# Start-up loads and bias tables, bf16 sample masks, and the order of two heads' matmuls in a two-layer hybrid decoder step

## The diff under test

The one-hots and the two small tables of the start (`oh`, `relx`, `vrows`) move from the room of the split weights to that of `cz`, which the mixer uses later. ScalarE and GpSimd no longer wait for the eight start-up tiles and the sample bias. Each of the five row tiles of x gets its own room and semaphore, and all five loads are issued directly behind the constants. The bias matmuls write other PSUM banks. The sample mask is written as bf16 and multiplied by a bf16 selection matrix, where both were fp32. In the prompt output of a tile the loop over key blocks is outside and that over the two heads inside.

```diff
@@ places in SBUF
-        yst, yout = at("yst", [P, 2, D], r_cat), at("yout", [P, 4, D], r_cat)
+        yst, yout = at("yst", [P, 4, D], r_cat), at("yout", [P, 4, D], r_cat)
-        oh = at("oh", [P, LS + NTP], r_whi)
+        oh, relx, vrows = at("oh", [P, LS + NTP], r_cz), at("relx", [P, P], r_cz + 6720), at("vrows", [P, P], r_cz + 7232)
+        row_of_b = at("row_of_b", [32, 2 * P], region(512), BF16)
+        mask_s = at("mask_s", [32, LS], r_cat + 4 * TOK * 4, BF16)
@@ sync
             def x_rows(t):
-                if t >= 2:
-                    sp.wait_ge(tiles, t - 1)
...
-                sp.dma_start(yst[0:rows_of(t), t % 2, :], src).then_inc(s_xrow[t % 2], 16)
+                sp.dma_start(yst[:, t, :] if t < 4 else yst_s[:, :], src).then_inc(s_xrow[t], 16)
 
             sp.dma_start(cst[:, :], a['consts']).then_inc(s_cst, 16)
-            x_rows(0)
-            x_rows(1)
+            for t in range(5):
+                x_rows(t)
...
-            for t in range(2, 5):
-                x_rows(t)
@@ scalar
             act.wait_ge(tiles, 7)
-            act.activation(tp_sb[:, 0:512], ps[0:NH, 4, :], ACT.Copy, scale=1 / SCALE).then_inc(tp_done, 1)
+            act.activation(tp_sb[:, 0:512], ps[0:NH, 3, :], ACT.Copy, scale=1 / SCALE).then_inc(tp_done, 1)
...
-            act.wait_ge(zeroed, 4)
-            act.wait_ge(tiles, T_START)
@@ gpsimd
-            pool.wait_ge(tiles, T_START)
@@ vector
-            dve.tensor_scalar(bias_s[:, :].rearrange("p (a b) -> p a b", a=3), ps[:, 0:3, 0:LT], 1 / SCALE, None, ALU.mult).then_inc(zeroed, 1)
+            dve.tensor_scalar(bias_s[:, :].rearrange("p (a b) -> p a b", a=3), ps[:, 4:7, 0:LT], 1 / SCALE, None, ALU.mult).then_inc(zeroed, 1)
+            dve.tensor_copy(row_of_b[:, :], C('row_of', 32)).then_inc(mask_b_done, 1)
...
-                dve.tensor_scalar(work_s[:, :], work_s[:, :], TAKEN / 2, NEG, ALU.is_gt, ALU.mult).then_inc(masks_done, 1)
+                dve.tensor_scalar(mask_s[:, :], work_s[:, :], TAKEN / 2, NEG, ALU.is_gt, ALU.mult).then_inc(masks_done, 1)
@@ tensor
-                pe.wait_ge(s_xrow[t % 2], 16 * (t // 2 + 1))
+                pe.wait_ge(s_xrow[t], 16)
...
-            pe.wait_ge(x_updates, 3)
+            pe.wait_ge(x_updates, 4)
...
-            pe.wait_ge(x_updates, 5)
-            pe.wait_ge(zeroed, 3)
             pe.wait_ge(relx_done, 1 + DT)
...
-                        pe.matmul(ps[:, bank, 0:t1 - t0], C('row_of', 32, P, P * g), work_s[:, t0:t1], start=True, stop=False)
+                        pe.matmul(ps[:, bank, 0:t1 - t0], row_of_b[:, P * g:P * (g + 1)], mask_s[:, t0:t1], start=True, stop=False)
...
-                    for e in range(2):
-                        h = 2 * (m % 4) + e
-                        for kb in range(m // 4 + 1):
+                    for kb in range(m // 4 + 1):
+                        for e in range(2):
+                            h = 2 * (m % 4) + e
                             ins = pe.matmul(ps[64 * e:64 * e + 64, 6, 0:P], vn[:, kb, HD * h:HD * (h + 1)], pTp[:, e, P * kb:P * (kb + 1)],
                                             start=kb == 0, stop=kb == m // 4)
```

More of the change, by code:

```diff
@@ L199, in trunk @@
         v_sb = at("v_sb", [P, 4, TOK], r_sg)
-        yout_s = at("yout_s", [DB * DT, D], r_sg)
+        yout_s, yst_s = at("yout_s", [DB * DT, D], r_sg), at("yst_s", [DB * DT, D], r_sg)
         probs = at("probs", [P, 2, 2, SEQ], r_sg)
@@ L260, in trunk @@
         sstat = at("sstat", [P, 2, 6], region(48))
+        row_of_b = at("row_of_b", [32, 2 * P], region(512), BF16)
+        mask_s = at("mask_s", [32, LS], r_cat + 4 * TOK * 4, BF16)
         ident_b, mask_b[0] = at("ident_b", [P, P], region(256), BF16), at("mask0", [P, P], region(256), BF16)
         rel_sb = at("rel_sb", [P, NH], region(32))
-        relx = at("relx", [P, P], r_wlo + 4096)
         epsb = at("epsb", [P, 1], region(32))
         pt_sb = at("pt_sb", [1, DB * NPG], region(DB * NPG * 4), I32)
-        vrows = at("vrows", [P, P], r_wlo + 8192)
         srow = at("srow", [P, 2, WC], r_vn + 4096)
@@ L300, in trunk @@
         s_in, s_oh, s_scr, rows_copied = sem("start_loads"), sem("onehots_loaded"), sem("bias_scratch"), sem("bias_rows_copied")
-        s_xrow = [sem("xrow0"), sem("xrow1")]
+        s_xrow = [sem(f"xrow{t}") for t in range(5)]
         zeroed, relx_done, tp_done = sem("zeroed"), sem("relx_done"), sem("tp_done")
@@ L693, in _ @@
             act.wait_ge(tiles, 7)
-            act.activation(tp_sb[:, 0:512], ps[0:NH, 4, :], ACT.Copy, scale=1 / SCALE).then_inc(tp_done, 1)
-            act.activation(tp_sb[:, 512:NTP], ps[0:NH, 5, 0:NTP - 512], ACT.Copy, scale=1 / SCALE).then_inc(tp_done, 1)
+            act.activation(tp_sb[:, 0:512], ps[0:NH, 3, :], ACT.Copy, scale=1 / SCALE).then_inc(tp_done, 1)
+            act.activation(tp_sb[:, 512:NTP], ps[0:NH, 7, 0:NTP - 512], ACT.Copy, scale=1 / SCALE).then_inc(tp_done, 1)
             act.wait_ge(tp_done, 2)
             act.dma_start(a['scratch'][:, 0:ROWS, :], tp_sb[:, :].unsqueeze(1).to_broadcast([NH, ROWS, NTP])).then_inc(s_scr, 16)
-            act.wait_ge(zeroed, 4)
-            act.wait_ge(tiles, T_START)
             with act.Fori(0, DEPTH) as l:
@@ L1450, in _ @@
                 for c in range(KC):
-                    ins = pe.transpose(ps[:, 2 * (t % 4) + c // 4, P * (c % 4):P * (c % 4) + r], yst[0:r, t % 2, c * P:(c + 1) * P], ident[0:r, 0:r])
+                    ins = pe.transpose(ps[:, 2 * (t % 4) + c // 4, P * (c % 4):P * (c % 4) + r], (yst[:, t, c * P:(c + 1) * P] if t < 4 else yst_s[:, c * P:(c + 1) * P]), ident[0:r, 0:r])
                 ins.then_inc(tiles, 1)
@@ L1457, in _ @@
             pe.wait_ge(s_oh, 16 * (DT + 1))
-            pe.wait_ge(x_updates, 3)
-            pe.matmul(ps[0:NH, 4, :], rel_sb[0:32, :], oh[0:32, LS:LS + 512], start=True, stop=True)
-            pe.matmul(ps[0:NH, 5, 0:NTP - 512], rel_sb[0:32, :], oh[0:32, LS + 512:LS + NTP], start=True, stop=True).then_inc(tiles, 1)
-            pe.wait_ge(x_updates, 5)
-            pe.wait_ge(zeroed, 3)
+            pe.wait_ge(x_updates, 4)
+            pe.matmul(ps[0:NH, 3, :], rel_sb[0:32, :], oh[0:32, LS:LS + 512], start=True, stop=True)
+            pe.matmul(ps[0:NH, 7, 0:NTP - 512], rel_sb[0:32, :], oh[0:32, LS + 512:LS + NTP], start=True, stop=True).then_inc(tiles, 1)
             pe.wait_ge(relx_done, 1 + DT)
             for b in range(3):
-                ins = pe.matmul(ps[:, b, 0:LT], relx[:, :], oh[:, LT * b:LT * (b + 1)], start=True, stop=True)
+                ins = pe.matmul(ps[:, 4 + b, 0:LT], relx[:, :], oh[:, LT * b:LT * (b + 1)], start=True, stop=True)
             ins.then_inc(tiles, 1)
@@ L1702, in prompt_logits @@
                     if m == 0:
-                        hold(pe, "pe", mask_b_done, 2 + (l + 1) * (QB - 1))
+                        hold(pe, "pe", mask_b_done, 3 + (l + 1) * (QB - 1))
                     for e in range(2):
```

## The computation

```python
for l in range(DEPTH):                       # DEPTH = 2, D_MODEL = 1024, D_FF = 2816
    x = x + 0.5 * swiglu(rmsnorm(x, norm_ffn1[l]), gate1[l], up1[l], down1[l])
    h = rmsnorm(x, norm_mix[l]); z = h @ w_in[l]
    y_conv = short_conv(z); y_pool = multi_pool(z)
    y_attn = sparse_attention(z)             # 8 heads of 64
    x = x + concat(y_conv, y_pool, y_attn) @ w_o[l]
    x = x + 0.5 * swiglu(rmsnorm(x, norm_ffn2[l]), gate2[l], up2[l], down2[l])
y = rmsnorm(x, norm_final)

def sparse_attention(q, k, v, qi, wi, ki):
    s = sum over 8 index heads of wi * relu(qi @ ki)          # causal
    idx = top_k(s)                           # 128 keys of up to 512 for a prompt query, 256 of 1028 for a sample query
    logits = q @ k[idx] / 8 + rel_bias[bucket(qpos - idx)]
    return softmax(logits) @ v[idx]
```

## Baseline

| what | value |
|---|---|
| time, median of 3 runs | 2424.28 us (2423.91 to 2430.02) |
| time of the profiled execution | 2426.37 us |
| its span | 2424.6 us |
| TensorE (PE) busy | 2331.2 us, 96% of the span |
| VectorE, ScalarE, GpSimd busy | 44%, 31%, 40% |
| share of TensorE in the chain that ended last | 91% |
| mean busy share of the DMA engines, 640 to 690 us (sample keys of layer 0) | 0.91, at 302 GB/s |
| the same, 690 to 740 us, and 740 to 775 us (prompt tiles) | 0.88, and 0.32 |
| granted TensorE clock, 0 to 37 us, and 37 to 41 us | 0.68, and 0.55 of full speed |

### Its profile

How to read it: one execution, slowest core, us unless ns; L and a number is a source line. 1 busy time by engine, 2 the same in 40 slices (tenths; PEclk the granted TensorE clock), 3 DMA queues, 4 the chain that set the end, 5 groups by cost and what they waited for, 6 DMA issues and landing times.

```text
span 2424.6 us, 52208 instructions
## 1 busy us (share of the span) xinstructions
PE 2331.2 (96%) x19223; PEld 2209.9 (91%) x19227; DVE 1063.3 (44%) x1795; ACT 762.2 (31%) x1087; POOL 962.9 (40%) x511
## 2 busy tenths in 40 slices
PE   6999999899988999999999999998999899999998
PEld 5999999879855999999999999996997479999998
DVE  4233233689743323323353323355895533332334
ACT  4222222542334422222242222245224443222124
POOL 4434433536403443343453343452661034344332
PEclk7999999999999999999999999999999899999999
DMA  4333322313794332332323333231248832232231
GB/s 130 107 104 109 105 86 85 83 44 88 234 296 147 105 93 74 94 96 77 104 83 96 111 108 97 87 85 41 79 122 285 275 107 73 86 95 87 78 95 63
DMA packets 335540, 267.57 MB, mean 110 GB/s; under 512 B 35438, under 2 KB 283720, under 8 KB 335392
## 3 DMA queue, kind: packets, MB, share of 16 engines
q1 hardware_dynamic: 334880, 265.73, 36.0%
q0 software_dynamic: 512, 0.13, 0.0%
q10 hardware_dynamic: 16, 0.02, 0.0%
HBM read 258.72 MB, written 12.49 MB: 112 GB/s over the span
## 4 chain that ended last, share of the span: by engine, by line
PE 91%; issue 3%; ACT 2%; DVE 2%; SPq 1%; DMA 1%; POOL 0%; DVEq 0%; ACTq 0%; POOLq 0%
PE ps L1367 79%; PE ps L1629 2%; PE ps L1682 1%; PE ps L1727 1%; PE ps L1708 1%; PE ps L1717 1%; PE ps L1650 1%; PE ps L1542 1%; DVE sq L1049 1%; PE ps L1705 0%; DVE normed L1070 0%; PE ps L1559 0%; PE ps L1530 0%; PE ps L1641 0%; SPq L491 0%
## 5 line engine op out<-in xcount | busy, mean ns | idle before, releaser
L874 POOL TENSOR_TENSOR w_lo<-raw,w_hi 128x1024 fp32r<-128x1024 f32 (+1 forms) x336 | 797.2, 2386 | 1135.5 <-ACT w_hi L613 1132.6
L1367 PE MATMUL ps<-h_hi,w_hi 128*128 128x272 f32 x3904 | 810.6, 289 | 32.1 <-POOL h_lo L879 10.6
L1367 PE MATMUL ps<-h_hi,w_lo 128*128 128x272 f32 x3904 | 805.8, 288 | 0.0
L1367 PE MATMUL ps<-h_lo,w_hi 128*128 128x272 f32 x3648 | 755.0, 289 | 0.0
L1367 PEld LDWEIGHTS ps<-h_hi,w_hi 128*128 128x128 f32 x3904 | 610.9, 189 | 37.5 <-issue 16.9
L1367 PEld LDWEIGHTS ps<-h_hi,w_lo 128*128 128x128 f32 x3904 | 612.1, 189 | 0.0
L1367 PEld LDWEIGHTS ps<-h_lo,w_hi 128*128 128x128 f32 x3648 | 572.8, 189 | 0.0
L613 ACT ACTIVATE w_hi<-raw 128x1024 fp32r<-128x1024 f32 (+1 forms) x336 | 343.1, 1041 | 222.3 <-DMA raw<-in_ffn_gate 178.3
L1106 DVE SCALAR_TENSOR_TENSOR xT<-ps,xT 128x544 f32<-128x544 f32 x352 | 254.8, 724 | 249.8 <-PE ps L1367 248.7
L1367 PE MATMUL ps<-act_hi,w_hi 128*128 128x272 f32 x1408 | 290.6, 287 | 0.0
L1367 PE MATMUL ps<-act_hi,w_lo 128*128 128x272 f32 x1408 | 289.7, 288 | 0.0
(11 more groups left out here) (233 smaller groups left out, 1743.3 us busy)
## 6 DMA issues: line engine op xcount, KB each, us to landing
raw<-in_ffn_gate SPq DMA_DIRECT2D x88, 512.0 KB, 3.8
raw<-in_ffn_up SPq DMA_DIRECT2D x88, 512.0 KB, 3.9
raw<-in_ffn_down SPq DMA_DIRECT2D x88, 512.0 KB, 3.4
ring<-in_cache_k SPq DMA_DIRECT2D x128, 256.0 KB, 3.7
ring<-in_cache_v SPq DMA_DIRECT2D x128, 256.0 KB, 3.6
raw<-in_w_in SPq DMA_DIRECT2D x48, 512.0 KB, 3.8
raw<-in_w_o SPq DMA_DIRECT2D x16, 512.0 KB, 4.4
bias_by_distance<-bias_by_distance SPq DMA_DIRECT2D x16, 317.0 KB
```

Of the source, the lines that this page charges most:

```text
L874: pool.tensor_tensor(w_lo[:, c % 6, 0:n], raw[:, c % 3, 0:n], w_hi[:, c % 6, 0:n].bitcast(F32), ALU.subtract).then_inc(units_split, 1)
L1367: ins = pe.matmul(out[:, hf, :], w, x[:, HT * hf:HT * (hf + 1)], start=first and w is w0 and x is xh, stop=last and w is w1)
```

## A guess before measuring

TensorE, busy for 96% of the span, was taken to bound the kernel. Start 6.5, sample masks 4 and prompt outputs 6.5 us summed to 17 us: 2424.3 - 17 = 2407 us, range 2400 to 2416.

## Timing with the edit

New time over old: 0.9977, so close to no change.

The changed kernel takes 2420.83 us (median of 16 runs, 2413.62 to 2427.22) against 2426.46 us for the kernel before in 16 runs of the same measurement; the ratio is 0.9977, 95% interval 0.9968 to 0.9986. It is faster by 5.6 us, where 17 were forecast.

What follows compares the result with a forecast made beforehand.

Steps and rivals of the forecast that it cites:

- the start: Before TensorE's first layer: no ScalarE wait for the sample bias and earlier rows of x save 6.5 us together.
- the masks: Sample masks, twice per layer: bf16 cuts each from 2.07 to some 0.6 us; 6 us, only 4 counted.
- the outputs: Prompt outputs: alternating heads overlap column groups, saving 4 us per layer; 6.5 us counted for both layers.
- the dropped wait: Start, ScalarE: without its 4.49 us wait for the sample bias, its table load moves from 27.62 to about 23.8: 3.8 us.
- the early rows of x: Start: rows of x asked for at once give some 3 us, less than TensorE's 4.91 us wait for them.
- a start at a lower clock: Start: its three-quarters full clock falls further, one way to no change at about 2422 us; within 0.3% had chance 0.05.

## Afterwards

### Why the sum was too large

**What made the kernel faster.** Two of the three parts. With the start alone changed the kernel took 0.9988 of its time (2.9 us less), with the order of the two heads alone 0.9983 (4.1 us less), with the bf16 masks alone 0.9996 (no difference that can be told). The whole change measured 0.9977 (5.6 us less) and, in a later measurement, 0.9961 (9.4 us less). The forecast put 17 us on the sum: 6.5 for the start, 4 for the masks and 6.5 for the outputs. It counted from 2424.3 us, the median of three runs, while the kernel before took 2426.5 us in the 16 runs beside the result. Of the 11.4 us between 17 and 5.6, the traces place 4 at the masks, 2.2 at the start and 1.2 at the outputs; for the other 4.0 the granted clock is the likely reason.

**The sample masks: the step that failed.** The forecast said that each mask falls from 2.07 to 0.6 us, four times, and that 4 of these 6 us reach the end. The first half holds: 0.59 us. The second does not: no gain at the end can be told from nothing. The second mask of a layer stands between the last logits and a wait for the exponentials of these logits, which ScalarE makes from what VectorE read earlier; the mask ran inside that wait. When it shrank by 1.5 us, the wait grew from 0.33 to 1.82 us. The lead from the first mask ran into keys that had not landed: over both layers TensorE waited 4.8 us for them instead of 1.8. In the four traces with fp32 masks this wait was 1.8, 2.1, 0 and 0.9 us, a mean of 1.2, in the four with bf16 masks 4.8, 5.1, 3.4 and 2.7 us, a mean of 4.0. So 5.9 us of instructions (four times 1.48) came back as 3.0 us of waits for exponentials (twice 1.49) and, by the means, 2.8 us of waits for keys. Putting the fp32 masks back into the changed kernel left its ratio at 0.9958 beside 0.9961.

**The start: right mechanism, wrong size.** The forecast had 6.5 us, 3.8 from the dropped wait and 3 from the early rows of x. TensorE's first layer began 4.30 us earlier (36.72 to 32.42), ScalarE's table load 4.65 us earlier (27.62 to 22.97). So the rows gave some 1 us: the bias evacuation on ScalarE moved only from 22.38 to 21.34 us. The forecast had named the reason and undersized it: the vectors queue behind 2 MB of x and arrive so late that VectorE begins at 13.39 instead of 9.69 us, and its five copies of x then run one behind the other to 19.2 us, where they had ended at 20.3. Another 0.34 us lies in GpSimd's first subtraction for h, which took 2.16 us instead of 1.82, beginning beside VectorE casts that had run earlier, alone, before the change. The bf16 masks have a part in this: they add a third cast. In the two kernels with the new start and fp32 masks the subtraction took 1.34 and 1.33 us, and TensorE began 8.63 us behind ScalarE's table load (23.60 to 32.23, and 23.21 to 31.84) instead of 9.45. So preparing the bf16 masks cost the new start 0.8 us. With the start alone changed the lead at the first layer was 4.5 us and the gain at the end 2.9 us (0.5 to 5.1). What the forecast feared, a start at a lower clock, did not come: it put the clock before the first layer at three quarters, and the trace has 0.68 before and 0.73 after (0 to 37 us).

**The prompt outputs: nearly right.** Forecast 4 us per layer, 6.5 counted in all; the trace has 3.0 per layer (four tiles of 12 by 0.26 us and four of 16 by 0.49), 6.0 in all. Tiles of 8 gave nothing: both orders take 0.66 us. A part came back, though not to DMA: the waits for split weights of GpSimd (`w_lo`), one of which stands ahead of each output projection, grew from 8.6 to 9.3 us over both layers, and with the loop order alone changed to 9.2. So some 5.3 us are left.

**The clock of the layers: not in the sum at all.** The three parts as the traces have them add to 9.6 us (4.3, 0 and 5.3); measured were 5.6 us, and 9.4 in the later measurement. That the clock took the rest is argued from what follows and not shown to that size. TensorE idles for 1.3 to 2.3 us at many places of this kernel, and behind some of them its granted clock is at the lower level for some microseconds. The change makes one such wait (for the exponentials, 1.82 us) and makes the work between the last three waits of the attention stage (1.4, 1.5 and 1.7 us) shorter. Behind the first, both traces of the whole change show the lower clock in layer 0; with the masks alone changed it fell some 10 us earlier instead, behind a wait of 3.8 us for keys, and was full again there; in the four other traces with a variant and in the kernel before it was full behind this place. Behind the second, all four traces with the new order and unfilled waits start the output projection of layer 0 at the lower clock, while the kernel before and the one with only its start changed have the full clock there (with only the masks changed it fell about a microsecond later). On one chip the mean clock was 0.9820 for the change (6 executions) and 0.9841 before (11); with four of the waits in each layer filled by products that nothing reads it was 0.9840, and the time 2414.4 instead of 2418.5 us (6 executions each, which overlap in time and clock). With the fp32 masks put back it was 0.9842 (5 executions), as high as before, at 2418.2 us. So on that chip the lower clock goes with the bf16 masks, whose wait for the exponentials is the one that is new, and the masks may save some time at an equal clock that the lower clock takes back. On the other chip the masks alone left the clock as it was (0.9850 beside 0.9855) and the order of the heads alone lowered it (0.9838), so one culprit for both is not shown.

The low clock held for 87.0 us of the span with the change and for 77.2 us with the filling (means over the executions), 9.8 us apart, for 4.1 us of time. From one execution of the whole change to the next it went with less: at a mean clock of 0.979 the low level held for 29 us more of the span than at 0.985, for 8.1 us of time, 0.28 us for each. The Trainium skill, "TensorE: Matmul & The Clock Gate", section "HAM oscillation — how this bites in real kernels", prices time at the lower clock at half of it; by that rule the 9.8 us would be 4.9 us, near the 4.1 measured, while the executions of one kernel show the 0.28 above and not a half.

What stays open: how much of the gap between 9.6 and 5.6 us is clock, and how much of the 4.1 us between the filled and the unfilled kernel is more than chance. The filling also covers waits that the kernel before has, and the times scatter by 3 to 4 us from one execution to the next. Between the first layer's start and the first mask the profiled lead fell from 4.3 to 2.1 us; there, past the low clock of the layer's first microseconds, the trace after has 13.7 us at the lower clock and the one before 3.4, at waits that both have, and the other kernels' traces have 6.7 to 13.6 us, so this part is taken as chance.

### What to carry to other kernels

An instruction on the busiest engine is worth its time only if no wait follows that ends on something else. Here a mask shortened by 1.48 us lengthened the wait behind it by 1.49. So, before a saving is added up, look at the next wait behind it, even one of 0.3 us, and at what ends it. Where the DMA engines were 0.91 busy, a saving ahead of their stream was mostly lent. On TensorE, a saving that turns work into idle time of one or two us may cost the clock of the microseconds behind it, so compare the mean granted clock of several executions as well as the times.

### What the runs showed of the hardware

- Filling idle TensorE time with products that nothing reads did not cost time and may have saved some: 0.9948 (0.9936 to 0.9961) of before, where the same kernel without them had 0.9961 (0.9949 to 0.9974). The waits filled were 1.4 to 1.8 us.
- The granted clock was at its lower level behind waits of TensorE of 1.82 us (0.57 to 0.64 in the four us from 671, in both traces of the whole change) and 1.73 us, and full behind a wait of 0.33 us at the same place.
- Two heads whose outputs go to different halves of the partitions (0 to 63 and 64 to 127) gain from alternating only from three key blocks on: with two blocks, 8 instructions took 0.66 us in either order; with four, 16 took 1.58 us head after head and 1.09 us alternating.
- A VectorE cast of 128x128 elements took 0.23 us in the kernel before and 1.68 us in the one after, where GpSimd's two subtractions of weights (25.58 to 30.25 us) ran beside it; the next cast, of 32x256, took 2.45 us and ended with them. The Trainium skill, "SBUF — State Buffer", section "Who interferes with whom", says that a cast in a two-port mode and a GpSimd instruction shut each other out for a whole instruction, and the trace agrees: the casts end just behind the subtractions (at 28.0 and 30.4 us, with one subtraction half way through the 4.67 us and the second over at 30.25).
